# Last expert round of a mixture-of-experts layer written out, its rows joined by one-hot matmuls, last LayerNorm overlapped

**Trace summary.** The page is one execution under the profiler, slowest core; times in us unless marked ns, Lnnn a source line. Parts: engine busy times, 40 slices in busy tenths (PEclk is TensorE's granted clock), DMA queues, the critical chain, the costliest instruction groups (busy, mean ns, idle before and its releaser), DMA issues.

```text
span 2344.2 us, 35854 instructions
## 1 busy us (share of the span) xinstructions
PE 2114.0 (90%) x14347; PEld 1934.3 (83%) x14347; DVE 1217.9 (52%) x1761; ACT 913.0 (39%) x1381; POOL 172.2 (7%) x248
## 2 busy tenths in 40 slices
PE   7999889799999998999788799896699999999990
PEld 5777657699999997999777699895599999999990
DVE  1343540533223324666689857314467676767674
ACT  0032430422112113434355455104366666566654
POOL 2011210000000000000034300001100000000001
PEclk9999999899999997999899899997799999999995
DMA  5226662943223310222456422122577777677765
GB/s 146 72 84 208 197 218 55 375 128 93 61 73 90 100 39 19 73 73 88 112 168 189 120 91 72 55 83 88 191 240 236 252 246 250 226 263 227 265 227 170
DMA packets 295889, 349.39 MB, mean 149 GB/s; under 512 B 10920, under 2 KB 249816, under 8 KB 295724
## 3 DMA queue, kind: packets, MB, share of 16 engines
q1 hardware_dynamic: 282502, 299.67, 40.8%
q0 software_dynamic: 12768, 47.52, 5.4%
q10 hardware_dynamic: 504, 0.60, 0.1%
HBM read 299.90 MB, written 47.85 MB: 148 GB/s over the span
## 4 chain that ended last, share of the span: by engine, by line
PE 39%; DVE 8%; issue 1%; ACT 1%; DMA 1%; POOL 1%; POOLq 0%; DVEq 0%; ACTq 0%; SPq 0%
PE ps L1421 9%; PE ps L1330 9%; PE ps L1437 8%; PE ps L1423 7%; PE ps L1424 1%; PE ps L1233 1%; DVE arena L2265 1%; DVE ring L2297 1%; PE ps L1364 1%; PE ps L1319 1%; DVE ring L2298 1%; POOL sorted_x L801 1%; DVE arena L2324 1%; DVE arena L2332 0%; DVE arena L2308 0%
## 5 line engine op out<-in xcount | busy, mean ns | idle before, releaser
L1421 PE MATMUL ps<-xgs,blk_hi 128*128 128x384 f32 x1232 | 244.2, 337 | 2.8 <-DVE xgs L2480 2.8
L2144 DVE TENSOR_TENSOR fw_l<-ring,fw_h 128x1024 fp32r<-128x1024 f32 (+1 forms) x60 | 79.7, 1332 | 287.6 <-ACT fw_h L1635 287.6
L1421 PEld LDWEIGHTS ps<-xgs,blk_hi 128*128 128x128 f32 x1232 | 219.1, 189 | 3.5 <-issue 3.0
L1635 ACT ACTIVATE fw_h<-ring 128x1024 fp32r<-128x1024 f32 (+1 forms) x60 | 68.5, 1145 | 391.0 <-PE ps L1126 335.8
L2475 DVE TENSOR_TENSOR blk_lo<-arena,blk_hi 128x2048 fp32r<-128x2048 f32 (+1 forms) x98 | 197.6, 2024 | 17.2 <-ACT blk_hi L1828 17.2
L1423 PEld LDWEIGHTS ps<-xgs,blk_lo 128*128 128x128 f32 x1408 | 182.5, 192 | 0.0
L1423 PE MATMUL ps<-xgs,blk_lo 128*128 128x192 f32 x1408 | 182.4, 272 | 0.0
L1828 ACT ACTIVATE blk_hi<-arena 128x2048 fp32r<-128x2048 f32 (+1 forms) x98 | 166.0, 1704 | 30.0 <-DMA arena<-in_moe_w 30.0
L853 PE MATMUL ps<-xT,ring 128*128 128x288 f32 x640 | 158.2, 410 | 2.8 <-DVEq L1928 1.9
L853 PEld LDWEIGHTS ps<-xT,ring 128*128 128x128 f32 x640 | 122.6, 192 | 37.3 <-DVEq L1928 2.0
L1437 PE MATMUL ps<-blk_hi,hs 128*128 128x512 f32 x528 | 150.1, 392 | 0.0
(11 more groups left out here) (481 smaller groups left out, 3973.0 us busy)
## 6 DMA issues: line engine op xcount, KB each, us to landing
arena<-in_moe_w SPq DMA_DIRECT2D x76, 1024.0 KB, 5.5
ring<-in_moe_w SPq DMA_DIRECT2D x50, 1024.0 KB, 5.4
ring<-in_ssd_w_in SPq DMA_DIRECT2D x48, 512.0 KB, 4.6
ring<-in_ffn_w SPq DMA_DIRECT2D x44, 512.0 KB, 5.2
ring<-in_cache_k SPq DMA_DIRECT2D x64, 256.0 KB, 3.0
arena<-in_cache_v SPq DMA_DIRECT2D x48, 256.0 KB, 2.9
arena<-in_moe_w SPq DMA_DIRECT2D x24, 512.0 KB, 4.0
sorted_x<-ring POOLq DMA_DIRECT2D x1, 10752.0 KB, 33.1
```

Source lines behind the costliest of these rows:

```text
L1421: mmul(o[:, 0:2 * CAP], wh[:, k, :], xgs[:, k, :, :].rearrange("p u n -> p (u n)"), start=(k == 0), stop=False)
L1635: f(fw_h[:, n % RAW, 0:K, :], ring[:, m % RAW, 0:K, (n % 2) * P:(n % 2 + 1) * P], ACT.Copy).then_inc(w_hi, 1)
L2144: tt(fw_l[:, n % RAW, 0:K, :], ring[:, m % RAW, 0:K, (n % 2) * P:(n % 2 + 1) * P], fw_h[:, n % RAW, 0:K, :].bitcast(F32), ALU.subtract).th ...
```

**Old kernel.**

| | us |
|---|---|
| median of 3 runs | 2341.17 (2338.95 to 2351.36) |
| the profiled execution, its time | 2345.83 |
| the profiled execution, its span | 2344.2 |
| PE busy | 2114.0 (90% of the span) |
| DVE busy | 1217.9 (52%) |
| ACT busy | 913.0 (39%) |
| POOL busy | 172.2 (7%) |

**Computes.**

```python
D_MODEL, N_EXPERTS, TOP_K, D_FF_EXPERT, DN_ALPHA = 1024, 8, 2, 1408, 4 ** 0.25

def moe_swiglu(x, router, w1, w3, w2):
    logits = (x @ router).astype(F32)
    top_v, top_i = lax.top_k(logits, TOP_K)
    gates = jax.nn.softmax(top_v, axis=-1)
    out = jnp.zeros(x.shape, F32)
    for e in range(N_EXPERTS):
        g_e = jnp.sum(jnp.where(top_i == e, gates, 0.0), axis=-1)
        out = out + g_e[..., None] * swiglu(x, w1[e], w3[e], w2[e])
    return out.astype(x.dtype)

ff = moe_swiglu(x, ...)
x = layer_norm(DN_ALPHA * x + ff, p['ln_ffn_g'][layer], p['ln_ffn_b'][layer])
```

**Modification.** The loop of every engine runs one round less, and the last round is written out behind it. The row gathers, now of ten pieces through four buffers, are issued at the start of the last round, and VectorE adds the rows with their gates during it (`early_row`). Slots of the last round read zeros there. For those rows VectorE builds one-hot tiles (`last_hot`) from each row's place in the last round, TensorE transposes them in that round's down phase, and after it the outputs of the last round are split from PSUM into high and low parts (`yl_h`, `yl_l`), multiplied with the one-hot tiles into PSUM, and added to `xt` (`row_join`). They aren't stored and gathered. The LayerNorm's steps of different chunks are interleaved, and its scaling is two fused VectorE operations in place of one ScalarE and two VectorE operations. In the loop, ScalarE's rounding of blocks 2 and 3 of the next round, and VectorE's subtraction of block 2, come after the copies of the outputs instead of before them.

```diff
+        slot_of = expand[:].rearrange("p a b -> p (a b)")[:, 2 * P:4 * P]
+        y_rows = [y_s[:, 0, :], y_s[:, 1, :], xg[:, 0, :], xg[:, 1, :]]
+        junk = [at(D * n, D) for n in range(3)]
+        last_hot = [y_low[:, 2 * P * c:2 * P * (c + 1)] for c in range(NCH)] + [expand[:].rearrange("p a b -> p (a b)")[:, 0:2 * P]]
+        hot_t = split_at("hot_t", 30720, 2, T)
+        yl_h, yl_l = split_at("last_h", 13312, 2, D), split_at("last_l", 13312 + 2 * D, 2, D)
+        rel, g_last = g_w[:, 1260:1270], g_w[:, 1270:1275]
...
+        y_in = [sem(f"y_in{n}") for n in range(4)]
         end_dve, end_act, fin_ok = sem("end_dve"), sem("end_act"), sem("fin_ok")
         out_st = sem("out_st")
+        END_ACT = dict(sum0=1, sum1=2, std0=4, sum2=5, std1=7, sum3=8, std2=10, sum4=11, std3=13, std4=15)
+        END_DVE = dict(row0=11, row1=12, mean0=13, row2=14, mean1=15, row3=16, mean2=17, row4=18, mean3=19, mean4=20)
 
         block = ctx.enter_context(nc.Block())
 
...
                     moe_block(r + 1, e, b)
+            e = sp.value_load(expert_of[0:1, ds(rounds, 1)], min_val=0, max_val=NE - 1)
+            for b in range(NSLOT, BLOCKS):
+                s_, v_ = released(rounds, b - NSLOT)
+                sp.wait_ge(s_, v_)
+                sp.sem_inc(slot_free, 1)
+                moe_block(rounds, e, b)
             for c in range(NCH + 1):
                 sp.wait_ge(fin_ok, c + 1)
...
                 pool.sem_inc(y_free, 1)
-            pool.wait_ge(blk_lo, BLOCKS * rounds + 3)
-            for n in range(NSLOT):
-                pool.wait_ge(blk_in[n], 16 * (3 * rounds + 1))
+            pool.wait_ge(xg_tr, rounds + 1)
             pool.sem_inc(y_free, 1)
-            for c in range(5):
-                m = CHUNKS[c][0]
-                pool.indirect_dma_start(out=ya[0:m, c, :], out_offset=None, in_=YG, in_offset=place(c)).then_inc(y_in[c], 16)
-                pool.indirect_dma_start(out=yb[0:m, c, :], out_offset=None, in_=YG, in_offset=place(5 + c)).then_inc(y_in[c], 16)
+            for n in range(10):
+                m = CHUNKS[n // 2][0]
+                if n >= 4:
+                    pool.wait_ge(end_dve, n - 3)
+                pool.indirect_dma_start(out=y_rows[n % 4][0:m], out_offset=None, in_=YG, in_offset=place(n // 2 + 5 * (n % 2))).then_inc(y_in[n % 4], 16)
             pool.wait_ge(k_out, 32)
...
                     if f == 2:
                         pe.wait_ge(up_free, FET * (r + 1) + 2)
                         sorted_in(r + 1)
+            pe.wait_ge(xs_lo, 4 * (rounds + 1))
+            for f in range(FET):
+                up_tile(rounds, f)
+            pe.wait_ge(y_up_a, rounds + 1)
+            pe.wait_ge(y_up_d, rounds + 1)
+            for f in range(FET):
+                down_tile(rounds, f)
+                if f == 2:
+                    pe.wait_ge(up_free, FET * (rounds + 1) + 2)
+                    pe.wait_ge(dve_step.sem, dve_step["lh_ok"])
+                    for c, (m, _) in enumerate(CHUNKS):
+                        for u in range(2):
+                            last = tr(ps[:, c // 2, 2 * P * (c % 2) + P * u:2 * P * (c % 2) + P * u + m], last_hot[c][0:m, P * u:P * u + P], ident[0:m, 0:m])
+                    last.then_inc(pe_step.sem, 1)
+            pe.wait_ge(act_step.sem, act_step["lh_up"])
+            for c, (m, c0) in enumerate(CHUNKS):
+                if c >= 2:
+                    pe.wait_ge(end_dve, END_DVE[f"row{c - 2}"])
+                for g in range(2):
+                    for q, (u, y) in enumerate(((0, yl_h), (0, yl_l), (1, yl_h), (1, yl_l))):
+                        if c == 0:
+                            s_ = dve_step if y is yl_l else act_step
+                            pe.wait_ge(s_.sem, s_[f"y{'l' if y is yl_l else 'h'}{2 * g + u}"])
+                        last = mmul(ps[0:m, 2 * (c % 2) + g, :], hot_t[:, u, c0:c0 + m], y[:, u, 512 * g:512 * g + 512], start=(q == 0), stop=(q == 3))
+                last.then_inc(pe_step.sem, 1)
...
+
+            with act.Fori(0, rounds) as r:
+                up_round(r)
                 blk_round(r, 15)
                 blk_round(r, 16)
                 sorted_hi(r + 1)
                 blk_round(r, 17)
-                for b in range(4):
+                for b in range(2):
                     blk_round(r + 1, b)
                 act.wait_ge(dn_mm, FET * (r + 1))
                 f(y_low[0:NS].rearrange("p (g n) -> p g n", g=2), ps[NS:P, 6:8, :], ACT.Copy).then_inc(y_low_ok, 1)
                 act.wait_ge(y_free, r + 1)
                 f(y_s[:, 0, :].rearrange("p (g n) -> p g n", g=2), ps[:, 4:6, :], ACT.Copy).then_inc(y_up_a, 1)
-
-            sm, nm, vs, sd, rs, nr_ = [stat[:, 8 * n:8 * n + 5] for n in range(6)]
-            for c in range(5):
+                for b in range(2, 4):
+                    blk_round(r + 1, b)
+
+            up_round(rounds)
+            for b in range(15, BLOCKS):
+                blk_round(rounds, b)
+            act.wait_ge(pe_step.sem, pe_step["lh_mm"])
+            for c, (m, c0) in enumerate(CHUNKS):
+                v = ps[:, c // 2, 2 * P * (c % 2):2 * P * (c % 2 + 1)].rearrange("p (u n) -> p u n", u=2)
+                i = f(hot_t[:, :, c0:c0 + m], v[:, :, 0:m], ACT.Copy)
+            i.then_inc(act_step.sem, 1)
+            act.wait_ge(dn_mm, FET * (rounds + 1))
+            for g in range(2):
+                for u in range(2):
+                    f(yl_h[:, u, 512 * g:512 * g + 512], ps[:, 4 + 2 * u + g, :], ACT.Copy).then_inc(act_step.sem, 1)
+
+            sm, nm, vs, sd = [stat[:, 8 * n:8 * n + 5] for n in range(4)]
+
+            def row_sum(c):
                 m = CHUNKS[c][0]
-                act.wait_ge(end_dve, 3 * c + 1)
-                f(junk[0:m], xt[0:m, c, :], ACT.Identity, accum_out=sm[0:m, c:c + 1]).then_inc(end_act, 1)
-                act.wait_ge(end_dve, 3 * c + 2)
-                f(junk[0:m], xt[0:m, c, :], ACT.Square, bias=nm[0:m, c:c + 1], accum_out=vs[0:m, c:c + 1]).then_inc(end_act, 1)
-                act.wait_ge(end_act, 4 * c + 2)
+                act.wait_ge(end_dve, END_DVE[f"row{c}"])
+                f(junk[c % 2][0:m], xt[0:m, c, :], ACT.Identity, accum_out=sm[0:m, c:c + 1]).then_inc(end_act, 1)
+
+            def row_std(c):
+                m = CHUNKS[c][0]
+                act.wait_ge(end_dve, END_DVE[f"mean{c}"])
+                f(junk[2][0:m], xt[0:m, c, :], ACT.Square, bias=nm[0:m, c:c + 1], accum_out=vs[0:m, c:c + 1]).then_inc(end_act, 1)
+                act.wait_ge(end_act, END_ACT[f"std{c}"] - 1)
                 f(sd[0:m, c:c + 1], vs[0:m, c:c + 1], ACT.Sqrt, bias=eps[0:m, 0:1], scale=1.0 / D).then_inc(end_act, 1)
-                act.wait_ge(end_dve, 3 * c + 3)
-                f(xt[0:m, c, :], xt[0:m, c, :], ACT.Identity, bias=nr_[0:m, c:c + 1], scale=rs[0:m, c:c + 1]).then_inc(end_act, 1)
+
+            row_sum(0)
+            for c in range(1, 5):
+                row_sum(c)
+                row_std(c - 1)
+            row_std(4)
 
...
+            for n in range(4):
+                v = slice(n * NS, (n + 1) * NS)
+                i = dve.tensor_tensor_scan(slot_of[:, v], ones[:, 0:NS], ones[:, 0:NS], min(n, 2) * NS - 1.0, ALU.mult, ALU.add)
+            link(i)
...
-            cp(n_rounds[:], incl[0:1, NE - 1:NE]).then_inc(dve_step.sem, 1)
+            tsc(n_rounds[:], incl[0:1, NE - 1:NE], -1.0, None, ALU.add).then_inc(dve_step.sem, 1)
...
-            with dve.Fori(0, rounds) as r:
+            def up_round(r, at_tile):
+
                 for v in range(FET):
                     b = 2 * (v % 2)
                     dve.wait_ge(lc_ok, FET * r + v + 1)
...
                     blk_rest(r, v + 3)
                     dve.wait_ge(si_ok, FET * r + v + 1)
                     tt(e_m[:, v % 2, :], e_s[:, v % 2, 0, :], e_s[:, v % 2, 1, :], ALU.mult).then_inc(hm_ok, 1)
+                    at_tile(v)
                 hidden_lo(r, FET - 1)
+
+            with dve.Fori(0, rounds) as r:
+                up_round(r, lambda v: None)
                 for b in (14, 15, 16):
                     blk_rest(r, b)
                 sorted_lo(r + 1)
                 blk_rest(r, 17)
-                for b in range(3):
+                for b in range(2):
                     blk_rest(r + 1, b)
                 dve.wait_ge(dn_mm, FET * (r + 1))
                 dve.wait_ge(y_free, r + 1)
                 dve.wait_ge(y_low_ok, r + 1)
                 y2 = lambda v: v[0:NS].rearrange("p (g n) -> p g n", g=2)
                 tt(y2(y_s[:, 1, :]), ps[0:NS, 6:8, :], y2(y_low), ALU.add).then_inc(y_up_d, 1)
-
-            sm, nm, vs, sd, rs, nr_ = [stat[:, 8 * n:8 * n + 5] for n in range(6)]
-            dve.wait_ge(in_par, 16 * 17)
-            def scaled_rows(c):
+                blk_rest(r + 1, 2)
+
+            def early_row(n):
+
+                c = n // 2
                 m = CHUNKS[c][0]
                 v = xt[0:m, c, :]
-                dve.wait_ge(end_act, 4 * c + 4)
-                link(tt(v, v, ln_row_g[0:m], ALU.mult))
```

(109 more changed lines are left out.)

**Estimate beforehand.** TensorE was taken to bound every expert round, followed by a serial 57.1 us tail; a new tail of 4.5 + 22.8 + 3.5 = 30.8 us saves 26.3 us, less 0.5 us for shifted roundings: 2315.5 us, range 2308 to 2327.

**Effect.** Run time went down by 1.2%.

The kernel took 2315.70 us (median of 4 runs, 2312.57 to 2318.83), against 2341.95 us for the kernel before beside it (2338.95 to 2351.36): ratio 0.9881, 95% interval 0.9848 to 0.9914, or 1.2% faster. The span of the profiled execution fell from 2344.2 to 2316.4 us, by 27.8 us.

A forecast was written before the change was run, and what follows sets the result against it.

The forecast's parts named there:

- The tail is serial, and store and gathers set its start: Behind the last down matmul: a serial 57.1 us tail, first row addition after 13.31 us of idle VectorE; store and gathers removed.
- The first joined chunk is ready 4.5 us behind the last matmul: Start of the new tail: copies, subtractions and one-hot matmuls overlap by quarters, first joined bank 4.5 us behind the last down matmul.
- VectorE sets the pace, 4.15 us per chunk, with 2 us of waits for ScalarE: Join and LayerNorm in the tail: five chunks at 4.15 us are 20.8 us, plus about 2 us of waits for ScalarE.
- five times 0.3 us of small operations: VectorE's pace in the tail: an estimated 0.3 us of small operations per chunk, besides the 1.28 us operations.
- The two halves of the shorter run: VectorE per chunk in the tail: one addition from PSUM instead of two, and two fused norm operations, 1.28 us each.
- The early additions fall into gaps: Last round: ten additions at 1.28 us and the one-hot tiles fall into VectorE's gaps while TensorE is the limit.
- The shifted block roundings cost 0.5 us: Round starts: two ScalarE roundings, about 1.9 us each, delay its first copy about 1.8 us; 0.5 us counted in all.
- the clock would fall in the join: Join in the tail: a fall of TensorE's clock there would cost up to 5 us.
- the three stretches of the tail: New tail: 4.5 us to the first joined bank, 22.8 us of VectorE's run, 3.5 us to close; 30.8 us in all.

**Why the prediction was right, and where its steps were off.**

The forecast was 2315.5 us, with a range from 2308 to 2327 us and faster as the likeliest case by far. Measured were 2315.70 us. That the two agree within 0.2 us is chance: single runs of the changed kernel spread over 6 us, and the terms behind the number were off by more than that.

**The main cause.** The kernel before had a serial tail of 57.1 us behind its last down matmul, in which TensorE did nothing and which set the end; the change cuts it to 29.6 us. The larger part comes from taking the rows of the last round out of the store and gather path and adding all other rows during the last round: with everything but the new LayerNorm the kernel took 2325.12 us, against 2344.08 us of the kernel before beside it, and its tail was 19.3 us shorter. The new LayerNorm alone gave 2335.46 us against the same, and a tail 9.4 us shorter. The sum, 28.7 us, is close to the 27.5 us of both together.

**The tail is serial, and store and gathers set its start.** The prediction read this from VectorE's 13.31 us of idle time ahead of its first row addition. In the kernel before, the stores of the last rows were issued at 2291.04 and 2291.68, and the first gather only at 2296.86:

```profile
2291.04 0.56 POOL L812 DMA_DIRECT2D sorted_y<-arena  x1 [70.65 <-DVE arena L2524]
...
2296.86 1.00 POOL L822 DMA_INDIRECT arena<-sorted_y,pos_i  x1 [4.63 <-issue]
```

The step held: with only the last round written out, and rows still stored and gathered, the first addition stayed 15.0 us behind the last down matmul and the time didn't move (ratio 0.9992, 0.9977 to 1.0006).

**The first joined chunk is ready 4.5 us behind the last matmul.** VectorE's first joined addition came 3.8 us behind it: ScalarE's four copies and VectorE's four subtractions overlapped with the first chunk's matmuls, the last of which started at 2289.98, when the last subtraction had just ended (2289.92). The term was 0.7 us too long. The rest of the wait is filled by the copies (2.07 us) and subtractions (2.48 us, the first 0.6 us behind the first copy).

**VectorE sets the pace, 4.15 us per chunk, with 2 us of waits for ScalarE.** Predicted were 22.8 us from first joined addition to the last vector operation, measured 22.3 us. This chain of waits of the changed kernel (start, us, what) shows it:

```profile
2288.19 4.12 PE ps L1489 x15
...
2292.33 1.30 DVE arena L2648
...
2293.65 1.15 ACT arena L1929 x2
2294.80 1.13 ACT arena L1934 x2
...
2295.95 1.28 ACT L1936
...
2298.61 0.15 DVE stat L2653
...
2307.86 1.20 DVE arena L2660
...
2309.08 1.28 DVE arena L2661
...
2310.43 1.20 DVE arena L2660
...
2311.64 1.28 DVE arena L2661
```

TensorE's one-hot matmuls hold the end until 2292.3, ScalarE between 2293.65 and 2298.6, once, with its table load (1.28 us) in it; only from 2298.61 on, for 14.3 of the 22.3 us, is every piece of the chain VectorE's. Its idle time says the same: in the 22.3 us VectorE waited 1.35 us for ScalarE and three times, 1.42 us in all, for TensorE, whose eight matmuls for a chunk take 1.8 us where an addition takes 1.28. The prediction left these waits for TensorE out. Against that, its five times 0.3 us of small operations came to some 0.4 us, since they overlapped with the large ones: fifteen large operations at 1.28 us (19.2) and 2.8 us of waits leave no more of the 22.3. So two terms inside this sum were off by about 1 us, one up and one down, and cancelled; that the stretch came out within 0.5 us is in part luck. The price of an operation was taken from the rows of before, and it stayed: 1.28 us for a fused one with 1024 columns. The Trainium skill, "VectorE: DVE Perf Modes", section on the TRN2 errata, gives (N + 151) / 0.96 ns for an fp32 tensor_tensor; at 1024 columns that is 1.22 us by estimate, and the traces show 1.22 us for it and 1.28 us for the fused form.

**The two halves of the shorter run.** One addition per chunk less was to give 5 x 1.28 = 6.4 us; with the old LayerNorm kept the run from first addition to last vector operation fell from 37.2 to 30.6 us, by 6.6 us. The new order and fused scaling alone brought it to 27.3 us, by 9.9 us. Together they gave 14.8 us, not 16.5; why they fall short of their sum by 1.7 us was not taken apart. How much of the 9.9 us is the order and how much the fusion was not separated.

**The early additions fall into gaps.** They did. VectorE was busy for 62.51 us of the last round, not 52.73, and TensorE's round was 76.9 us with the ten additions in it and 76.9 us with the additions and their gathers moved behind the last down matmul. In the tail the same work cost 20.7 us (50.3 against 29.6 us of tail): 12.8 us of additions, and for the rest mainly waits for gathers.

**The shifted block roundings cost 0.5 us.** This step missed, on the safe side: they cost nothing that can be seen. Before, ScalarE had been idle for 2.05 us at this place, and two roundings take 3.71 us. The prediction put them at about 1.9 us each, as they are, but the 1.15 us of half as many columns that it names as its source would give 2.3 us when doubled. ScalarE's first copy from an up tile did come later in a loop round (7.2 us behind the round's first matmul, where it was 6.1 us), 1.1 us later and not 1.8, since before the change the output copies had themselves stood behind a block rounding and came 0.45 us later than now. TensorE saw nothing of it: rounds start 77.1 us apart in both kernels, and six of them take 462.8 us in both. The prediction had also kept open that the clock would fall in the join, for up to 5 us. In the changed kernel it didn't; this is the stretch of its join (columns: the stretch, its length, busy us of PE, PEld, DVE, ACT and POOL, then granted clock, DMA share and GB/s):

```profile
2290.00:2300.00 10.00, 7.78 (x34) 5.67 (x33) 6.65 (x9) 7.44 (x14) 0.00 (x0) 1.00 0.00 0
```

The granted clock is 1.00; TensorE had paused for only 0.78 us ahead of the join. In the kernel with all of the change but the new LayerNorm, TensorE paused for 3.62 us between two chunks of the join, and this is the stretch behind:

```profile
2300.00:2310.00 10.00, 7.16 (x16) 3.81 (x15) 7.78 (x12) 7.30 (x12) 0.00 (x0) 0.55 0.18 75
```

The granted clock is 0.55 there, and the join's matmuls started 0.43 us apart, the lower level of 1.2 GHz, where at the level of 2.4 GHz they started 0.23 us apart. With the additions of the gathered rows moved behind the last matmul, TensorE paused for 19.17 us inside the join, the clock fell as well (0.50 from 2312 to 2317), and the run from the first joined addition on was 23.5 us, 1.1 us longer than with the full clock. The Trainium skill, "TensorE: Matmul & The Clock Gate", section "Wait — 56ns, not 53.3ns?", gives 426.7 and 215.7 ns for 512 columns at the two levels; the first agrees, the second is 6% under the 0.23 us measured here, and the measurement decides.

The totals that were off (0.7 and 0.5 us in the tail, 0.5 us in the loop) all lay on one side and sum to 1.7 us, below what the timed runs can tell (the interval of their ratio is 0.66% wide, some 15 us).

**What to carry to other kernels.**

Where the last turn of a loop is followed by a serial tail, write that turn out and ask of each piece of the tail whether it needs the last turn's result at all. Here the ten additions of gathered rows didn't, and beside a TensorE-bound stretch they were free, where in the tail they cost 20.7 us; the rows that did come from the last turn went by matmul from PSUM in 3.8 us, where the way through DRAM had taken 16.5 us. Price such a change by the tail alone (its start, its pace per chunk, its close) from the durations in the trace: the three stretches of the tail came out within 0.7 us here. In the pace, ask of every engine that feeds the last one how long it takes per chunk; here TensorE's 1.8 us of matmuls per chunk, against 1.28 us for an addition, added 1.4 us that the sum had not.

**What the runs showed of the hardware.**

A row gather's issue on GpSimd, 0.95 us in most records, took far longer while VectorE ran block subtractions without a gap. Timeline of the changed kernel:

```profile
2261.10 0.95 POOL L834 DMA_INDIRECT ring<-sorted_y,pos_i  x1 [4.34 <-DVE arena L2607]
...
2265.64 4.48 DVE L2542 TENSOR_TENSOR blk_lo<-ring,blk_hi 128x2048 fp32r<-128x2048 f32 x2
2265.66 8.63 POOL L834 DMA_INDIRECT ring<-sorted_y,pos_i  x1 [3.61 <-DVE arena L2607]
...
2270.05 3.41 DVE L2542 TENSOR_TENSOR blk_lo<-arena,blk_hi 128x2048 fp32r<-128x2048 f32 x2
...
2273.39 2.66 DVE L2607 SCALAR_TENSOR_TENSOR arena<-arena,stat 128x1024 f32<-128x1024 f32 x2
2274.93 1.92 POOL L834 DMA_INDIRECT arena<-sorted_y,pos_i  x1 [0.64 <-DVE arena L2607]
```

The issue of 8.63 us starts with the first subtraction and ends 0.8 us behind the last one. A second gather, at 2221.26, took 2.71 us and ended 0.8 us behind a subtraction too. The kernel before shows it too, beside a row addition: the gather issued at 2304.41 took 1.27 us and ended 0.8 us behind the addition of 2303.57, which took 1.28 us. That the two engines get in each other's way there is read from these coincidences alone; no run took it apart. The Trainium skill, "SBUF — State Buffer", section "SBUF: two separate sides", says that VectorE and GpSimd share a pair of ports which one of them holds for a whole instruction, also when a VectorE operation has two SBUF inputs and GpSimd reads SBUF. The trace agrees with that in kind, as the subtractions have two SBUF inputs, but the issue of one gather ended only behind four subtractions in a row, and not behind the first. It cost nothing here: the early additions waited 0.48 and 0.82 us for their rows, and were done at 2282.49, 4.3 us ahead of the last down matmul's end.

ScalarE's two table loads of a round (1.28 us each) are in every loop round and in no written-out one. Since ScalarE isn't the limit of a round, that was worth nothing in time.
